# Extra expert blocks as further steps of the block pipeline, and another order of the roundings in a step

## The edit

The extra blocks become further steps of the same pipeline: an extra step has the up product of block b, the row transposes of b + 1, the down product of b - 1 and the hidden transposes of b, as a fixed step has. The last block's output goes through `yb_last`, which lies over `rows_T`. In a step ScalarE now does the rows of b + 1 before both halves of the second weight, and the third weight before the store of block b - 1. VectorE does the first weight's low part of b + 1 behind `hidden` of b (it was at the end of step b - 1), then the rows, both halves of the second weight, the hidden low part, the scaled output of b - 1 and the third weight. Rows that stand for no token get an index out of bounds, and the gather leaves them out.

```diff
@@ sync @@
-            weights(2, NE - 1, NE - 1)
...
-                            e = sp.value_load(exi[0:1, bass.ds(j, 1)], min_val=0, max_val=NE - 1)
-                            for n in range(3):
-                                weights(n, j + NE, e)
+                            e = sp.value_load(exi[0:1, bass.ds(j + 1, 1)], min_val=0, max_val=NE - 1)
+                            weights(0, j + NE, e)
+                            weights(1, j + NE, e)
+                            e_before = sp.value_load(exi[0:1, bass.ds(j, 1)], min_val=0, max_val=NE - 1)
+                            weights(2, j + NE - 1, e_before)
+            e_last = sp.value_load(exi[0:1, bass.ds(n_extra, 1)], min_val=0, max_val=NE - 1)
+            weights(2, n_extra + NE - 1, e_last)
@@ gpsimd, gather @@
-                                        in_offset=bass.IndirectOffsetOnAxis(ap=idc[par][:, 0:1], axis=0)
+                                        in_offset=bass.IndirectOffsetOnAxis(ap=idc[par][:, 0:1], axis=0),
+                                        bounds_check=SEQ - 1, oob_is_err=False
@@ tensor @@
-            block_step(NE - 1, NE // 2 - 1, 1, nxt=False)
...
+            up(NE - 1)
             with pe.If(n_extra > 0):
                 row_transposes(NE, NE // 2, 0)
-            down(NE - 1)
+            down(NE - 2)
+            hidden_transposes(NE - 1)
...
                                 up(j + NE)
-                                hidden_transposes(j + NE)
                             with pe.If(n_extra > j + 1):
                                 row_transposes(j + 1 + NE, q + NE // 2 + par, 1 - par)
                             with pe.If(n_extra > j):
-                                down(j + NE)
+                                down(j + NE - 1)
+                                hidden_transposes(j + NE)
+            down(n_extra + NE - 1)
@@ scalar, block_step @@
                 silu(b, first)
                 if nxt:
-                    high(1, b + 1, halves=(0,))
                     rows_high(b + 1)
-                    high(1, b + 1, halves=(1,))
+                    high(1, b + 1)
                 hidden_high(b)
+                high(2, b, first)
                 if not first:
                     store(b - 1, 1 - par)
-                high(2, b, first)
                 if nxt2:
                     high(0, b + 2)
@@ scalar, extra blocks @@
+                            with act.If(n_extra > j + 1):
+                                high(0, j + 1 + NE)
                             with act.If(n_extra > j):
+                                silu(j + NE)
+                            with act.If(n_extra > j + 1):
+                                rows_high(j + 1 + NE)
+                                high(1, j + 1 + NE)
+                            with act.If(n_extra > j):
+                                hidden_high(j + NE)
                                 high(2, j + NE)
-                                silu(j + NE)
-                                hidden_high(j + NE)
-                            with act.If(n_extra > j + 1):
-                                prepare(j + 1 + NE)
-                            with act.If(n_extra > j):
-                                store(j + NE, par)
+                                store(j + NE - 1, 1 - par)
+            act.wait_ge(dn_ev, n_extra + NE)
+            act.dma_start(y_dram[bass.ts(n_extra + NE - 1, P), :], yb_last).then_inc(y_last_out, 16)
@@ vector, block_step @@
                 hidden(b, first)
                 if nxt:
-                    low(1, b + 1, (0,))
+                    if not first:
+                        low(0, b + 1)
                     rows_low(b + 1)
+                    low(1, b + 1)
+                hidden_low(b)
                 if not first:
                     gated_rows(b - 1, r - 1 + par, 1 - par, fresh)
-                hidden_low(b)
-                if nxt:
-                    low(1, b + 1, (1,))
                 low(2, b)
-                if nxt2:
-                    low(0, b + 2)
@@ vector, extra blocks @@
                             with dve.If(n_extra > j):
-                                low(2, j + NE)
                                 hidden(j + NE)
-                                hidden_low(j + NE)
                             with dve.If(n_extra > j + 1):
                                 prepare(j + 1 + NE)
                             with dve.If(n_extra > j):
-                                gated_rows(j + NE, q + NE // 2, par)
+                                hidden_low(j + NE)
+                                gated_rows(j + NE - 1, q + NE // 2 - 1 + par, 1 - par)
+                                low(2, j + NE)
+            dve.wait_ge(dn_mm, n_extra + NE)
+            tt(yb_last[:, 0:HALF], SC0[:, :], g2b[:, 0:HALF], ALU.mult)
+            tt(yb_last[:, HALF:D], SC1[:, :], g2b[:, HALF:D], ALU.mult).then_inc(dn_ev, 1)
```

More of the change, by code:

```diff
@@ L49 @@
 BIG = 1e30
+ABSENT = 2 * SEQ
 (A_QI, A_KD, A_L64, A_L32, A_QD, A_KG) = range(6)
@@ L124, in trunk @@
         place_i = sb("place_i", [P, 2, NT], I32)
-        exi = sb("extra_expert", [P, MAXEXTRA], I32)
+        exi = sb("block_expert", [P, MAXEXTRA + 1], I32)
         nxi = sb("n_extra", [P, 3], I32)
@@ L188, in trunk @@
         xT = sb("rows_T", [P, KT, P])
+        yb_last = xT[:, :, :].rearrange("p k t -> p (k t)")
         x_hi = sb("rows_T_high", [P, KT, P], F32R)
@@ L243, in trunk @@
         sl = route(2, NT)
-        exf = route(MAXEXTRA)
+        exf = route(MAXEXTRA + 1)
         n_even_odd = route(2)
@@ L381, in trunk @@
         y_out = [sem("y_out0"), sem("y_out1")]
+        y_last_out = sem("y_last_out")
         fy_in = [sem("fy_in%d" % i) for i in range(NT)]
@@ L1077, in _ @@
             block_step(NE - 2, 0, nxt2=False)
-            block_step(NE - 1, 1, nxt=False, nxt2=False)
             act.wait_ge(y_zero, 16 * (MAXEXTRA // 4))
             n_extra = act.value_load(nxi[0:1, 0:1], min_val=0, max_val=MAXEXTRA)
[L1082 to L1086, removed]
             with act.If(n_extra > 0):
-                prepare(NE)
-            store(NE - 1, 1)
+                high(0, NE)
+            silu(NE - 1)
+            with act.If(n_extra > 0):
+                rows_high(NE)
+                high(1, NE)
+            hidden_high(NE - 1)
+            high(2, NE - 1)
+            store(NE - 2, 0)
             with act.Fori(0, MAXEXTRA // 4) as quad:
@@ L1096, in _ @@
                             j = 2 * q + par
+                            with act.If(n_extra > j + 1):
+                                high(0, j + 1 + NE)
                             with act.If(n_extra > j):
-                                high(2, j + NE)
-                                silu(j + NE)
-                                hidden_high(j + NE)
-                            with act.If(n_extra > j + 1):
-                                prepare(j + 1 + NE)
-                            with act.If(n_extra > j):
-                                store(j + NE, par)
+                                silu(j + NE)
[4 more added lines that the diff above has]
+                                hidden_high(j + NE)
+                                high(2, j + NE)
+                                store(j + NE - 1, 1 - par)
+            act.wait_ge(dn_ev, n_extra + NE)
+            act.dma_start(y_dram[bass.ts(n_extra + NE - 1, P), :], yb_last).then_inc(y_last_out, 16)
             for par in range(2):
-                n_par = act.value_load(nxi[0:1, par + 1:par + 2], min_val=0, max_val=MAXEXTRA // 2)
-                act.wait_ge(y_out[par], 16 * n_par + 16 * NE // 2)
+                n_par = act.value_load(nxi[0:1, 2 - par:3 - par], min_val=0, max_val=MAXEXTRA // 2)
+                act.wait_ge(y_out[par], 16 * n_par + 16 * (NE // 2 - par))
                 f((ssv, ss2)[par][:, :], eps[:, :], ACT.Copy)
+            act.wait_ge(y_last_out, 16)
             act.nop().then_inc(experts_left, 1)
@@ L1182, in _ @@
             cp(thr[:, :], iok[:, :])
-            cp(tokf[:, :], toki[:, :])
+            ts(tokf[:, :], toki[:, :], -float(ABSENT), None, ALU.add)
             for i in range(NT):
@@ L1465, in _ @@
                     ebi.rearrange("p (a e) -> p a e", a=1).broadcast_to([P, MAXEXTRA, NE]), ALU.is_ge))
-            link(v.tensor_reduce(exf, cmpj, AX.X, ALU.add))
+            v.memset(exf[:, 0:1], float(NE - 1))
+            link(v.tensor_reduce(exf[:, 1:MAXEXTRA + 1], cmpj, AX.X, ALU.add))
             link(ts(exf, exf, float(NE - 1), None, ALU.min))
@@ L1473, in _ @@
             dve.wait_ge(table_mm, 1)
-            cp(idx[:, :], SC2[:, 0:NBLK]).then_inc(idx_made, 1)
+            ts(idx[:, :], SC2[:, 0:NBLK], float(ABSENT), None, ALU.add).then_inc(idx_made, 1)
             def rows_low(b):
@@ L1498, in hidden_low, with block_step @@
                    ALU.subtract).then_inc(hidT_ev, 1)
-            def block_step(b, r, par, first=False, nxt=True, nxt2=True, fresh=False):
```

(19 more changed lines are left out.)

## What the kernel has to compute

```python
gate = jax.nn.softmax(top_v, axis=-1) * p_grp[:, None]
expert = grp[:, None] * EXPERTS_PER_GROUP + top_i
...
def run_block(args):
    xb, e = args
    return (jax.nn.silu(xb @ w1[e]) * (xb @ w3[e])) @ w2[e]
...
x = x + g2 * hier_moe(...)      # D_MODEL 1024, D_EXPERT 512
return rms_norm(x, final_gain)
```

## Baseline

| | before |
|---|---|
| time, median of 3 runs | 1433.47 us (1432.53 to 1437.43) |
| the profiled execution: its time, its span | 1435.01 us, 1433.1 us |
| busy over the span: PE, DVE, ACT | 1219.1 us (85%), 935.7 us (65%), 804.1 us (56%) |
| stretch 1000 to 1140 us (fixed blocks), busy: PE, DVE, ACT | 133.80, 126.14, 117.53 us |
| the same stretch: granted clock, DMA share, rate | 1.00, 0.98, 385 GB/s |
| stretch 1280 to 1340 us, busy: PE, DVE, ACT | 49.63, 42.23, 36.25 us |
| the same stretch: granted clock, DMA share, rate | 0.91, 0.83, 319 GB/s |
| stretch 1340 to 1433 us: PE busy, granted clock, DMA share | 34.85 us, 0.70, 0.65 |

### One profiled run, no edit

One profiled execution on the slowest core, in us unless ns is written; L12 is line 12 of the kernel. 1 busy time (PEld: TensorE's weight loads), 2 busy tenths in 40 slices (PEclk: granted clock), 3 DMA queues, 4 the chain that ended last, 5 costly groups with the idle time before them and its releaser, 6 DMA issues.

```text
span 1433.1 us, 15187 instructions
## 1 busy us (share of the span) xinstructions
PE 1219.1 (85%) x5220; PEld 880.4 (61%) x5220; DVE 935.7 (65%) x1222; ACT 804.1 (56%) x1062; POOL 82.9 (6%) x150
## 2 busy tenths in 40 slices
PE   1789899999999999753699999999999999997850
PEld 1545464646566564532477877777777877776630
DVE  5296542444444342348388999888888898986638
ACT  1042135253443524420578888888888888875716
POOL 1000000000000000000000000000000000000013
PEclk9998699999999999775799999999999999999975
DMA  8935512121303010512499999999999999979657
GB/s 317 381 124 177 205 59 59 59 73 45 109 8 118 1 45 0 220 55 108 149 365 389 386 387 383 392 387 392 397 385 386 385 385 389 386 292 389 228 193 305
DMA packets 74709, 340.74 MB, mean 238 GB/s; under 512 B 10018, under 2 KB 10546, under 8 KB 47540
## 3 DMA queue, kind: packets, MB, share of 16 engines
q1 hardware_dynamic: 59028, 282.63, 51.5%
q0 software_dynamic: 9456, 35.13, 7.0%
q10 hardware_dynamic: 6192, 22.55, 3.9%
HBM read 300.97 MB, written 39.32 MB: 237 GB/s over the span
## 4 chain that ended last, share of the span: by engine, by line
PE 55%; ACT 18%; DVE 17%; issue 6%; DMA 3%; SPq 1%; ACTq 0%; DVEq 0%; POOL 0%
PE PJ L832 25%; PE PJ L657 9%; PE SC L776 8%; ACT rows_T L1023 7%; ACT expert_weights_high L1015 6%; PE PJ L681 4%; DVE rows_T_low L1479 3%; ACT rows_T_high L1027 2%; DVE expert_weights_low L1216 1%; DMA mixer_tiles<-in_w_ada 1%; PE PJ L694 1%; PE SC L635 1%; PE OB L664 1%; DVE mixer_tiles L1157 1%; DVE gate_rows L1157 1%
## 5 line engine op out<-in xcount | busy, mean ns | idle before, releaser
L1216 DVE TENSOR_TENSOR expert_weights_low<-expert_weights,expert_weights_high 128x2048 fp32r<-128x2048 f32 x210 | 469.0, 2289 | 37.8 <-ACT expert_weights_high L1015 37.8
L1015 ACT ACTIVATE expert_weights_high<-expert_weights 128x2048 fp32r<-128x2048 f32 x210 | 393.4, 1907 | 72.9 <-DVE expert_out L1493 29.4
L832 PE MATMUL PJ<-expert_weights_high,rows_T_high 128*128 128x512 f32 x560 | 223.4, 399 | 40.3 <-DVE rows_T_low L1479 40.3
L657 PE MATMUL PJ<-mixer_weights,mixer_tiles 128*128 128x512 f32 x512 | 234.3, 612 | 0.1
L832 PE MATMUL PJ<-expert_weights_high,rows_T_low 128*128 128x512 f32 x560 | 219.5, 392 | 0.0
L832 PE MATMUL PJ<-expert_weights_low,rows_T_high 128*128 128x512 f32 x560 | 219.0, 391 | 0.0
L657 PEld LDWEIGHTS PJ<-mixer_weights,mixer_tiles 128*128 128x128 f32 x512 | 98.2, 197 | 114.5 <-issue 113.3
L832 PEld LDWEIGHTS PJ<-expert_weights_high,rows_T_high 128*128 128x128 f32 x560 | 105.8, 189 | 68.2 <-issue 34.1
L832 PE MATMUL SC<-expert_weights_high,hidden_T_high 128*128 128x512 f32 x280 | 114.3, 408 | 8.6 <-DVE expert_weights_low L1216 7.0
L832 PEld LDWEIGHTS PJ<-expert_weights_high,rows_T_low 128*128 128x128 f32 x560 | 105.8, 189 | 22.8
L832 PEld LDWEIGHTS PJ<-expert_weights_low,rows_T_high 128*128 128x128 f32 x560 | 106.1, 189 | 21.1
(11 more groups left out here) (253 smaller groups left out, 1388.4 us busy)
## 6 DMA issues: line engine op xcount, KB each, us to landing
expert_weights<-in_w SPq DMA_DIRECT2D x210, 1024.0 KB, 7.7
mixer_weights<-in_w_ada SPq DMA_DIRECT2D x11, 2048.0 KB, 9.1
expert_out_scratch<-expert_out ACTq DMA_DIRECT2D x35, 512.0 KB, 5.9
mixer_tiles<-in_x SPq DMA_DIRECT2D x16, 512.0 KB, 4.1
mixer_weights<-in_w_in SPq DMA_DIRECT2D x4, 2048.0 KB, 17.3
expert_out_scratch<-zeros POOLq DMA_DIRECT2D x4, 2048.0 KB, 10.6
mixer_weights<-in_w_out SPq DMA_DIRECT2D x2, 2048.0 KB, 7.3
x_scratch<-mixer_tiles SPq DMA_DIRECT2D x8, 512.0 KB, 2.6
```

The lines of the kernel that those rows point to most:

```text
L657: last = mm(acc[:, :], hTs[:, k, :], win[:, k, c0:c0 + HALF], start=(k == 0), stop=(k == KT - 1))
L832: last = mm(acc[:, :], lhs[:, k, :], rhs[:, k, cols], start=(k == 0 and m == 0), stop=(k == k_tiles - 1 and m == 2))
L1015: f(w_hi[:, n, half], raw[:, n, half], ACT.Copy).then_inc(hi_made[n], 1)
L1216: tt(w_lo[:, n, half], raw[:, n, half], w_hi[:, n, half].bitcast(F32), ALU.subtract).then_inc(lo_made[n], 1)
```

## Timing with the edit

The edit saved 2.6% of the run time.

| | before | after |
|---|---|---|
| median | 1433.0 us (1431.68 to 1437.43, 4 runs) | 1396.84 us (1395.62 to 1398.48, 4 runs) |
| ratio | | 0.9743, 95% interval 0.972 to 0.9767 |
| the profiled execution: its time, its span | 1435.01 us, 1433.1 us | 1396.97 us, 1395.2 us |

The kernel became 36 us faster. "Scaled output" is the down product times the gates (`expert_out`, for the last block `yb_last`), the last work of a block on VectorE. The spans differ by 37.9 us, and the starts of `silu` cut that into parts. `silu` of block 0 starts at 703.59 us before and at 702.65 after.

What follows compares the result with a forecast made beforehand. It took the fixed step to be bound by a chain of waits through the up product, not by transfers. 1433.5 less 15 us (fixed steps) and 20 us (tail) gave 1398 us, range 1382 to 1413.

Steps and rivals of the forecast that it cites:

- What sets the step: Fixed blocks: the chain of up product, half a rounding, rows and silu sets the 18.82 us step, no transfer.
- The new chain: Changed fixed step: silu 0.6, hidden 0.7, two subtractions 4.5, rows_T_low 1.24, up 11.2; about 18.25 us with handovers.
- The gain per step: Fixed blocks: 0.5 us less per step, some 15 us over 30 steps.
- TensorE's bound: Fixed step: TensorE's own work bounds it at 18.0 us; it had about 0.8 us idle per step before.
- The tail: Last fixed block's up product to last expert_out: 106.0 us falls to 86 with extra blocks as pipeline steps, gaining 20.
- The combining stage: The stage behind the tail: stays as it is.
- The way to the other side: Fixed steps: first weight's load misses the rounding, step grows 0.8 us, +26 against -18 in tail: 1441 us; slower 0.04.

## Review

### Why the prediction held in its sum, and where its steps missed

The main cause: with the order alone changed the kernel took 1413.05 us instead of 1434.5, because a fixed step fell from 18.89 to 18.20 us. The instruction that had stretched it is ScalarE's rounding of half of the second weight (1.91 us) between the silu and the next block's rows: with that alone put back into the changed kernel the step was 18.90 us and the time 1420.62. VectorE's new order was kept in that kernel and by itself brought nothing. With VectorE's two subtractions of the first weight back at the end of the step before, and ScalarE's order left as changed, the step even fell further, to 17.77 us, and the time to 1383.21. With the extra blocks alone made pipeline steps it took 1418.92 us, because the stretch from the last fixed block's silu to the last scaled output (the down product times the gates) fell from 94.8 to 77.4 us.

- **What sets the step.** For the kernel before, the prediction read a chain of up product, silu, half a rounding, rows and rows' low part, and not the DMA engines, though these were 98% busy. Right: in the changed kernel with all rows gathered again the engines moved 403 GB/s instead of 385, and its step was 18.20 us, as without them.
- **The new chain.** It put VectorE's two subtractions (4.5 us) in place of ScalarE's part and got 18.25 us. Right: 18.20 was measured. As `rows_T_low` waits for both engines, taking 1.91 us from ScalarE brought only 0.69.
- **The gain per step.** The prediction took "0.5 us per step, some 15 us over 30 steps"; this is the term that it mis-sized. It was 0.69 us per step and 20.9 us. The sum had used a late step of 18.82 us where the 30 steps average 18.89, had 18.25 for the new step instead of 18.20, and had rounded the difference of 0.57 down to 0.5.
- **TensorE's bound.** "TensorE's own work bounds it at 18.0" is wrong: 17.75 us, the sum of TensorE's pieces in a step of the 1383.21 us kernel, whose chain of waits is TensorE alone. The prediction subtracted the idle time that the profile of the kernel before gives (0.81 us per step) from the step, but from the start of the last transposes to the up product's start it was 1.44 us there (1278.16 to 1279.60), against 0.39 in the kernel where nothing is waited for: 1.05 us were lost at each seam. By the Trainium skill, Perfetto Trace Analysis, Tensor Engine Instruction (MATMUL, LD_WEIGHTS), the end of a matmul in a profile is an estimate and not a measurement. No run here shows how the ends come about; the records overlap, 0.39 us long at starts 0.23 us apart, which fits. The miss did not touch the sum, as VectorE's chain was longer, but it hid that the new order leaves 0.43 us of each step unused, 13.3 us over 31 steps. With VectorE's subtractions of the first weight back ahead of the silu, and the rest of the change kept, the kernel took 1383.21 us instead of 1396.84. So that part of the change costs some 13.6 us of what the rest brings.
- **The tail.** It forecast 86 us from the last fixed block's up product to the end of the last scaled output, and 20 us of gain. It was 89.1 us (1257.12 to 1346.17) and 17 us. Of the 3.1 us, 2.5 are the last down product, put at 5.6 and measured at 8.14, and 0.6 the three steps, 55.5 us instead of 54.9. TensorE stood idle for 7.0 us ahead of that product, while the third weight was rounded and subtracted, and the granted clock was then 0.50 (1.2 GHz) from 1336 to 1340 us: 24 matmuls took 8.14 us, where the 24 of the block before took 5.44. The kernel before had shown it: its last down product took 7.24 us, with the granted clock at 0.50 from 1376 to 1380. By the Trainium skill, TensorE: Matmul & The Clock Gate, What's actually happening, the clock has these two levels, 1.2 and 2.4 GHz; matmul starts 0.43 and 0.23 us apart in this trace agree.
- **The combining stage.** "Stays as it is" missed by 1.5 us: 49.0 against 47.5. With the extra blocks alone made pipeline steps it took 49.2 us, with the order alone changed 47.3, so the loss comes with the extra blocks' part. In the chain of waits the stage now begins with the last block's store, 5.03 us to its landing; why the stage as a whole lost 1.5 us was not tested and stays open.
- **The way to the other side.** A first weight that comes too late, at 1441 us, did not happen: the chain of the changed step has no wait for a transfer, and the step became shorter, not 0.8 us longer.

The misses, counted as gain, are 5.9 us more in the steps, 3 less in the tail, 1.5 less behind it, and 1.6 more ahead of the 30 steps, which the sum had left out. They cancelled one another in part: 3 us are left over in the profiled executions, 1.2 in the medians (36.2 us gained, 35 forecast). 1433.5 - 15 - 20 is 1398.5, given as 1398. That 1396.84 lies so near is in part luck. What the store behind the third weight's rounding does by itself was not tried.

### What to carry to other kernels

Where two engines feed one wait, shortening one side gains only up to the other: write out both sides in order of instructions, and move work of both into the time ahead of the event that starts them. Read TensorE's lost time from start to start at the seam of two steps, against a seam at which nothing waits, and not from the idle time in the profile. A DMA share of 98% does not by itself say that transfers set the time: look for an engine that waits for one. Take the cost of a matmul group that follows a wait from a group that stands behind such a wait, as here the last down product, and not from one in the full stream.

### What the runs showed of the hardware

GpSimd's tiny instructions grew with the new order. The instruction that writes `block_col_copy` (128 int32 values; "the copy" below) took 0.19 us before and 2.21 after, and the issue of the gather 0.98 and 2.92. The timeline of GpSimd of the kernel before, then those of GpSimd and VectorE of the kernel after:

```profile
1009.06 0.19 POOL L583 TENSOR_TENSOR block_col_copy<-block_col 128x1 int32<-128x1 int32 x1
```

```profile
1015.00 2.21 POOL L589 TENSOR_TENSOR block_col_copy<-block_col 128x1 int32<-128x1 int32 x1
1017.35 2.92 POOL L590 DMA_INDIRECT token_rows<-xn_scratch,block_col  x1
```

```profile
1014.87 4.49 DVE L1228 TENSOR_TENSOR expert_weights_low<-expert_weights,expert_weights_high 128x2048 fp32r<-128x2048 f32 x2
```

It is not the gather's new bounds: with all rows gathered the copy took 2.21 to 2.29 us, too, and with only the extra blocks changed 0.19. The copy starts 0.13 us behind a subtraction of 2.2 us with two inputs in SBUF and ends when that one ends; before, it fell beside `hidden`, whose second input is in PSUM. By the Trainium skill, SBUF — State Buffer, "SBUF: two separate sides", VectorE and GpSimd share one pair of ports as an exclusive lock, which a VectorE operation with two SBUF inputs holds for all its length against a GpSimd operation that reads SBUF; the trace agrees, with 2.21 us for the copy in place of 0.19. In the stretch from 1000 to 1140 us no engine's wait names GpSimd, so no cost of it shows here.
